# Paired splits, row sums on VectorE, gate stores on ScalarE's queue and squares summed on GpSimd

## What was changed

- The second stage splits two blocks of values with one instruction on ScalarE and one on VectorE (1024 columns in place of 512), and multiplies and splits two blocks of weights (704 columns) with one each.
- VectorE scales and adds the fetched rows with one instruction; ScalarE and GpSimd have nothing more to do with them.
- The eight stores of the last gates go from SyncE's queue to ScalarE's, right after the last gate block, ahead of the gelu of step 119 and of the rounding of `u` for step 121.
- GpSimd adds the eight blocks of squares into `h[:, 0]`, and TensorE makes one matmul against ones, except for the first norm of layer 0 (and the last norm, which has code of its own).
- VectorE's second stage is unrolled in layer 1 too.

```diff
@@ scalar: gates @@
                     nc.scalar.copy(g_all[:, :, 8 * g + 4:8 * g + 8], two_halves(g)[:, 0]).then_inc(half_rdy.sem, 1)
+                if tb + 1 == TB:
+                    act.wait_ge(tq_evac.sem, tq_evac.at(l, NQ))
+                    act.wait_ge(gq_evac.sem, gq_evac.at(l, NQ))
+                    for piece in range(PIECES):
+                        keys = slice(piece * (NK // PIECES), (piece + 1) * (NK // PIECES))
+                        act.dma_start(gate_dram[keys, :, ORDER[tb] * P:(ORDER[tb] + 1) * P].rearrange("a b t -> b a t"), g_all[:, keys]) \
+                            .then_inc(g_st[piece].sem, 16)
                 last_gelu(GATES_END[tb])
@@ sync @@
-                if n == 0:
-                    gates_made(TB - 1)
-                    for piece in range(3):
-                        store_gates(TB - 1, piece)
...
-            for piece in range(3, PIECES):
-                store_gates(TB - 1, piece)
@@ gpsimd @@
+        def squares_added(N):
+
+            pool.wait_ge(sq_rdy.sem, N * KC + 1)
+            for k in range(1, KC):
+                pool.wait_ge(sq_rdy.sem, N * KC + (k + 1))
+                if k > 1:
+                    pool.wait_ge(sa_rdy.sem, (N - 1) * (KC - 1) + (k - 1))
+                nc.gpsimd.tensor_tensor(h[:, 0], h[:, 0], h[:, k], ALU.add).then_inc(sa_rdy.sem, 1)
@@ tensor @@
-                for k in range(KC):
-                    scaled_columns(0, pj_bank(0), k, 0, g1_hi, g1_lo, pj_mm)
-                    if k == 0:
-                        pe.wait_ge(xa_evac.sem, xa_evac.at(l, sum_bank(2 * l) + 1 - KC))
-                    sums(2 * l, (k,))
+                projection(0)
+                pe.wait_ge(xa_evac.sem, xa_evac.at(l, sum_bank(2 * l) + 1 - KC))
+                sums(2 * l)
@@ scalar: second stage @@
-                act.wait_ge(v_mm.sem, M + 1)
-                nc.scalar.copy(v_hi[:, n % 4], wring[:, tile].rearrange("p k n -> p (k n)")
-                               [:, (n % G) * 512:(n % G + 1) * 512]).then_inc(vhi_rdy.sem, 1)
+                act.wait_ge(v_mm.sem, M + 2)
+                nc.scalar.copy(v_hi[:, n % 4:n % 4 + 2].rearrange("p a n -> p (a n)"), wring[:, tile].rearrange("p k n -> p (k n)")
+                               [:, (n % G) * 512:(n % G + 2) * 512]).then_inc(vhi_rdy.sem, 2)
@@ vector: second stage @@
+            def w_mult(B, buf, b):
+
+                if B:
+                    dve.wait_ge(wlo_rdy.sem, l * NB + B)
+                V.tensor_tensor(w32[:, :, 0:TD], act2[:, buf, b:b + 2, 0:TD], gate2[:, buf, b:b + 2, 0:TD], ALU.mult).then_inc(w32_rdy.sem, 2)
...
+            def expert_row(s):
+
+                b, pair = s % V_RING, vr_ld[s // 2 % V_PAIRS]
+                dve.wait_ge(pair.sem, pair.at(l, 32 * (s // V_RING + 1)))
+                if s == 0:
+                    dve.wait_ge(sel_rdy.sem, sel_rdy.at(l, NSG - 1))
+                    V.tensor_scalar(acc_s[:], v_rows_s[:, b], w_s[:, s:s + 1], None, ALU.mult).then_inc(as_rdy.sem, 1)
+                else:
+                    dve.wait_ge(as_rdy.sem, as_rdy.at(l, s))
+                    V.scalar_tensor_tensor(acc_s[:], v_rows_s[:, b], w_s[:, s:s + 1], acc_s[:], ALU.mult, ALU.add) \
+                        .then_inc(as_rdy.sem, 1)
```

More of the change, by code:

```diff
@@ L278, in build @@
     sq_rdy = S("sq_rdy", 2 * KC)
+    sa_rdy = S("sa_rdy", 2 * (KC - 1))
     sum_mm = S("sum_mm", 2)
@@ L360, in build @@
     vr_ld = [S(f"vr_ld{i}", 32 * len(range(i, SLOTS // 2, V_PAIRS))) for i in range(V_PAIRS)]
-    vs_rdy = S("vs_rdy", SLOTS)
     sel_rdy = S("sel_rdy", NSG - 1)
@@ L625, in load_rows @@
                 .then_inc(vr_ld[s // 2 % V_PAIRS].sem, 16)
[L627 to L634, removed]
         def load_mod(n):
@@ L654, in next_modulation @@
             pool.sem_inc(next_mods_rdy.sem, 1)
+        def squares_added(N):
[5 more added lines that the diff above has]
+                nc.gpsimd.tensor_tensor(h[:, 0], h[:, 0], h[:, k], ALU.add).then_inc(sa_rdy.sem, 1)
         for l in range(DEPTH):
+            if l:
+                squares_added(2 * l)
             pool.wait_ge(xa_evac.sem, xa_evac.at(l, 0))
@@ L686, in _ @@
             pool.sem_inc(pool_passed.sem, 1)
+            squares_added(2 * l + 1)
             pool.wait_ge(h_rdy.sem, h_rdy.at(l, 4))
@@ L735, in _ @@
                     load_rows(l, n + 1)
-                n, rest = divmod(at_ - V_FIRST - 1, V_EVERY)
-                if rest == 0 and 0 <= n < SLOTS:
-                    expert_row(l, n)
             if l == 0:
@@ L748, in _, with sums @@
             pe.sem_inc(sig.sem, sig.credit)
[L750 to L756, removed]
+        def sums(N):
+            if N == 0:
+                for k in range(KC):
+                    pe.wait_ge(sq_rdy.sem, k + 1)
+                    last = nc.tensor.matmul(ps[:, sum_bank(N), 0:T], ones, h[:, k], start=(k == 0), stop=(k == KC - 1))
+            else:
+                pe.wait_ge(sa_rdy.sem, N * (KC - 1))
+                last = nc.tensor.matmul(ps[:, sum_bank(N), 0:T], ones, h[:, 0], start=True, stop=True)
+            last.then_inc(sum_mm.sem, 1)
         pe.wait_ge(const_ld.sem, 16)
@@ L761, in _ @@
             if l == 0:
-                sums(0, range(KC))
+                sums(0)
             def tile_in(n):
@@ L833, in output_columns @@
                     last.then_inc(xo_mm.sem, 1)
-                    if m >= 2:
-                        sums(2 * l + 1, (m - 2,))
             def queries(m):
@@ L841, in queries @@
                     scaled_columns(SP_WQ0 + m, pq_bank(m), k, 1, g2_hi, g2_lo, pq_mm)
-                    if m == 0 and k >= KC - 2:
-                        sums(2 * l + 1, (k,))
+                if m == 0:
+                    sums(2 * l + 1)
             def values_turned(i):
@@ L1302, in v_hi_step, with w_hi_step @@
                 act.wait_ge(w_ld[tile].sem, (i + (l * FILLS + (W_PER[l] + U_PER) // WR + 1 + lap)) * 16)
-                act.wait_ge(v_mm.sem, M + 1)
-                nc.scalar.copy(v_hi[:, n % 4], wring[:, tile].rearrange("p k n -> p (k n)")
-                               [:, (n % G) * 512:(n % G + 1) * 512]).then_inc(vhi_rdy.sem, 1)
-            def w_hi_step(B, at_, p):
-                act.wait_ge(w32_rdy.sem, l * NB + (B + 1))
+                act.wait_ge(v_mm.sem, M + 2)
+                nc.scalar.copy(v_hi[:, n % 4:n % 4 + 2].rearrange("p a n -> p (a n)"), wring[:, tile].rearrange("p k n -> p (k n)")
+                               [:, (n % G) * 512:(n % G + 2) * 512]).then_inc(vhi_rdy.sem, 2)
+            def w_hi_step(B, at_):
+                act.wait_ge(w32_rdy.sem, l * NB + (B + 2))
                 cols = slice(0, T if isinstance(B, int) and B == 0 else TD)
-                nc.scalar.copy(w_hi[:, at_, cols], w32[:, p, cols]).then_inc(whi_rdy.sem, 1)
+                nc.scalar.copy(w_hi[:, at_:at_ + 2, cols], w32[:, :, cols]).then_inc(whi_rdy.sem, 2)
             plain = NB - 8 - 8 * GATES_END[-1]
@@ L1319, in _ @@
                 if s == 7:
-                    w_hi_step(0, 0, 0)
-                    w_hi_step(1, 1, 1)
+                    w_hi_step(0, 0)
                 hidden_step(NB // 8 - 1, s, split=s < 7, gelu=s > 0 or plain > 0)
[L1323 to L1326, removed]
+                if s == 6:
+                    v_hi_step(0, 0)
+            w_hi_step(2, 2)
             last_gelu(NB // 8)
             def unit_step(i, n, last_units):
-                if not (last_units and n >= 4 * G - 2):
+                if n % 2 == 0 and not (last_units and n >= 4 * G - 2):
                     v_hi_step(i, n + 2, (n + 2) // (4 * G))
-                if n % 2 == 0 and not (last_units and n >= 2 * G):
+                if n % 4 == 0 and not (last_units and n >= 2 * G):
                     b = n // 2 + G
-                    w_hi_step(i * (2 * G) + b, b % (2 * G), b % 2)
+                    w_hi_step(i * (2 * G) + b, b % (2 * G))
                 at_ = i * (4 * G) + n
[L1338 to L1342, removed]
                 if l == 0:
@@ L1863, in v_lo_step @@
                 n = n % (4 * G)
[L1864 to L1876, removed]
+                dve.wait_ge(vhi_rdy.sem, M + 2)
+                V.tensor_tensor(v_lo[:, n % 4:n % 4 + 2].rearrange("p a n -> p (a n)"), wring[:, n // G].rearrange("p k n -> p (k n)")
+                                [:, (n % G) * 512:(n % G + 2) * 512],
+                                v_hi[:, n % 4:n % 4 + 2].rearrange("p a n -> p (a n)").bitcast(F32),
+                                ALU.subtract).then_inc(vlo_rdy.sem, 2)
@@ new lines, in w_mult, with w_lo_step @@
+            def w_mult(B, buf, b):
+                if B:
+                    dve.wait_ge(wlo_rdy.sem, l * NB + B)
+                V.tensor_tensor(w32[:, :, 0:TD], act2[:, buf, b:b + 2, 0:TD], gate2[:, buf, b:b + 2, 0:TD], ALU.mult).then_inc(w32_rdy.sem, 2)
+            def w_lo_step(B, at_):
+                dve.wait_ge(whi_rdy.sem, l * NB + (B + 2))
```

(25 more changed lines are left out.)

## The computation

```python
def _layer(x, mods, params, attend):
    ...
    h = _rmsnorm(x, g1) * (1 + sc1) + sh1
    ...
    x = x + gt1 * (y @ w_out_l)
    h = _rmsnorm(x, g2) * (1 + sc2) + sh2
    x = x + gt2 * _peer(h, wq_l, sk_l, u_l, v_l)

def _peer(x, w_q, sub_keys, u, v):
    ...                       # top 16 of 128 x 128 keys per head: experts, gates
        h = jax.nn.gelu(jnp.einsum('tkd,td->tk', u[ec], xc))
        return jnp.einsum('tk,tkd->td', gc * h, v[ec])
```

## The kernel as it stood

| what | value |
|---|---|
| median of three runs | 2760.04 us |
| profiled execution: its own time / its span | 2767.51 us / 2765.7 us |
| busy: TensorE, VectorE, ScalarE, GpSimd | 96%, 74%, 48%, 29% |
| mean granted clock of TensorE | 0.984 |
| second stage of layer 0, 1035 to 1104 us: busy TensorE / VectorE | 68.90 / 67.97 of 69.00 us, 431 matmuls |
| second stage of layer 1, 2346 to 2415 us: busy TensorE / VectorE | 69.00 / 48.09 of 69.00 us, 430 matmuls |
| L1865 `v_lo`, 128x512, mean | 850 ns |
| L1649 `u_lo`, 128x1024, mean | 1222 ns |
| L634 `acc_s` on GpSimd, 128x1024, mean | 2581 ns |

### Its profile

How to read it: one execution, slowest core, us unless ns; L and a number is a source line. 1 busy time by engine, 2 the same in 40 slices (tenths; PEclk the granted TensorE clock), 3 DMA queues, 4 the chain that set the end, 5 groups by cost and what they waited for, 6 DMA issues and landing times.

```text
span 2765.7 us, 45861 instructions
## 1 busy us (share of the span) xinstructions
PE 2662.2 (96%) x16908; PEld 2598.5 (94%) x16908; DVE 2050.5 (74%) x4116; ACT 1332.8 (48%) x2509; POOL 813.2 (29%) x536
## 2 busy tenths in 40 slices
PE   7999999999999899999999899999999989999998
PEld 6979999999999899999998799998999989999998
DVE  3535686999895599999865457779988846677765
ACT  3444543356375444444444454433745734444443
POOL 0010008677700133333201000377765001222220
PEclk8999999999999999999999899999999999999999
DMA  7383359857947989898644124797587497777772
GB/s 301 131 313 129 126 177 348 238 144 182 269 143 256 353 305 343 321 336 324 253 157 151 60 103 164 270 298 205 127 242 208 152 335 276 264 272 268 259 271 78
DMA packets 274517, 632.86 MB, mean 229 GB/s; under 512 B 43888, under 2 KB 208112, under 8 KB 229296
## 3 DMA queue, kind: packets, MB, share of 16 engines
q1 hardware_dynamic: 218880, 517.29, 53.9%
q0 software_dynamic: 55472, 113.44, 13.6%
HBM read 535.59 MB, written 94.99 MB: 228 GB/s over the span
## 4 chain that ended last, share of the span: by engine, by line
PE 65%; DVE 22%; DMA 5%; issue 3%; SPq 2%; ACT 2%; POOL 0%; POOLq 0%; ACTq 0%; DVEq 0%
PE ps L1018 21%; PE ps L959 21%; PE ps L809 11%; DVE v_lo L1865 5%; DVE u_lo L1649 3%; DVE mod_p L1915 3%; DMA act_scratch<-act_h 3%; PE ps L831 2%; DVE w L1871 2%; PE ps L983 2%; DVE w_lo L1875 1%; SPq L498 1%; PE ps L920 1%; PE ps L989 1%; PE ps L754 1%
## 5 line engine op out<-in xcount | busy, mean ns | idle before, releaser
L959 PE MATMUL ps<-h_lo,u_hi 128*128 128x352 f32 x2048 | 667.5, 326 | 30.0 <-DVE u_lo L1649 28.7
L1018 PE MATMUL ps<-w_hi,v_lo 128*128 128x352 f32 (+1 forms) x2048 | 663.9, 324 | 23.0 <-DVE v_lo L1865 22.9
L1018 PE MATMUL ps<-w_lo,v_hi 128*128 128x352 f32 x2048 | 664.7, 325 | 0.0
L1018 PE MATMUL ps<-w_hi,v_hi 128*128 128x352 f32 x2048 | 663.3, 324 | 0.0
L959 PE MATMUL ps<-h_hi,u_hi 128*128 128x352 f32 x2048 | 662.6, 324 | 0.0
L959 PE MATMUL ps<-h_hi,u_lo 128*128 128x352 f32 x2048 | 662.3, 323 | 0.0
L1865 DVE TENSOR_TENSOR v_lo<-wring,v_hi 128x512 fp32r<-128x512 f32 x512 | 435.2, 850 | 186.4 <-ACT v_hi L1304 186.2
L706 POOL DMA_INDIRECT gate_scratch<-scat_g,scat_i x256 | 439.5, 1717 | 154.2 <-issue 100.9
L1304 ACT CAST v_hi<-wring 128x512 fp32r<-128x512 f32 x512 | 308.9, 617 | 269.0 <-PE ps L1018 268.7
L959 PEld LDWEIGHTS ps<-h_lo,u_hi 128*128 128x128 f32 x2048 | 386.6, 189 | 43.1 <-DVE u_lo L1649 41.8
L1649 DVE TENSOR_TENSOR u_lo<-wring,u_hi 128x1024 fp32r<-128x1024 f32 x256 | 312.9, 1222 | 153.1 <-ACT u_hi L1236 150.4
(11 more groups left out here) (265 smaller groups left out, 3670.1 us busy)
## 6 DMA issues: line engine op xcount, KB each, us to landing
wring<-in_u_t_dram SPq DMA_DIRECT2D x128, 1024.0 KB, 5.7
wring<-in_v_t_dram SPq DMA_DIRECT2D x128, 1024.0 KB, 5.7
act_scratch<-act_h SPq DMA_DIRECT2D x256, 176.0 KB, 5.9
gate<-gate_scratch SPq DMA_DIRECT2D x64, 704.0 KB, 6.3
act<-act_scratch SPq DMA_DIRECT2D x64, 704.0 KB, 8.5
gate_scratch<-g_all SPq DMA_DIRECT2D x32, 1024.0 KB, 8.1
wring<-in_w_ada_dram SPq DMA_DIRECT2D x24, 1024.0 KB, 6.3
mod_w<-in_w_mod_dram POOLq DMA_DIRECT2D x24, 1024.0 KB, 7.2
```

The source lines that it names most:

```text
L959: last = nc.tensor.matmul(ps[:, 6 + s % 2, 0:TD], u[:, s % 2, k], hx[:, k, 0:TD], start=(k == 0 and n == 0), stop=(k == KC - 1 and n == 2))
L1018: last = nc.tensor.matmul(ps[:, half * (KC // 2) + c, cols], v[:, of % 4, d], w[:, group * G + of, cols], start=(opening and k == 0), stop ...
```

## Expected

TensorE was taken to bound the kernel, busy 96% of the span. Idles of 48 us less 26 (waits), 13 (sums) and 2 (pairs) gave +7 us, plus some us for clock and pairs: 2770 us, range 2724 to 2788 us.

## Timing with the edit

Change in run time: +0.59%.

The changed kernel took 2779.77 us (median of 17 runs, 2774.82 to 2784.42) against 2762.6 us for the kernel before in the same comparison (17 runs): a ratio of 1.0059, with a 95% interval of 1.0049 to 1.0069. By the ratio it is about 16 us slower.

The account below looks back on a forecast made before the run.

Parts of the forecast that it names:

- the eight late gate stores in ScalarE's stream: After the last gates: eight stores hold ScalarE 24.5 us, TensorE lacks `u_hi` and idles some 24 us per layer, 48 more.
- The waits given back: Loads for the second stage no longer held up on SyncE's queue: waits of 10.1 and 4.0 us go, 26 less for both layers.
- The sums of squares: In three norms, 21 of 32 matmuls leave TensorE at about 0.64 us each, 13 us less; other projections cover GpSimd's adds.
- The pairs and the rows on VectorE: Second stage: work taken off VectorE and ScalarE is off the path; only some 2 us of layer 0's waits can return.
- the caveat of the forecast: Second stage: the pairs leave a shorter lead of finished values, which may cost as much as the some 2 us gained.
- The way to the other side: ScalarE's queue takes all eight stores at 0.4 us each, nothing stalls: 2720 us; faster by over 0.3% had chance 0.34.
- The clock that the forecast left open: After TensorE's idle in each layer: possibly a lower clock, allowed for only as some us together with the pairs.

## Afterwards

### Why the prediction was right, and what it had too small

The forecast was 2770 us, slower than before, with a range of 2724 to 2788 us and a chance of 0.41 for slower by over 0.3%. It measured 2779.77 us, against 2762.6 us for the kernel before in the same comparison (2760.04 us when the forecast was made). The cause is the one that was forecast, and its net price was forecast too small.

**Main cause: the eight late gate stores in ScalarE's stream.** Five of these 1 MB stores in a row had held SyncE's queue for 13.70 us before the change; the forecast went on from there, at 3.6 us for each further one, to 24.5 us for eight on ScalarE, and to an idle of 24 us for TensorE per layer. ScalarE's queue was taken for 24.49 us, and TensorE waited 24.8 us in layer 0 and 24.8 us in layer 1 for the split `u` that ScalarE had not rounded. That this is the cause was shown from both sides: the changed kernel with the stores back on SyncE's queue took 2755.68 us, 0.9965 of the kernel before, and the kernel before with only the stores on ScalarE's queue took 2793.66 us, 1.0109 of it. The 3.6 us does not come out of the two totals that the forecast names (three stores in 9.17 us and five in 13.70 us are 2.3 us apart per store); it is what the last two of the five took in the trace before, 3.62 and 3.67 us.

**The waits given back** were forecast at 26 us for both layers: 10.1 us for `v_lo` and 4.0 us for `u_lo` in layer 0, 9.2 and 2.7 us in layer 1. The two for `v_lo` went, and with them the second stage took 499.4 us in either layer in place of 510.5 and 510.3. The two for `u_lo` stood where the long idle stands now, ahead of the second stage. The second stage gained 22.0 us, 2.7 us more than its two waits. Part of this can be the clock: behind the wait of 10.1 us TensorE's granted clock was 0.50, the lower of its two levels (1.2 GHz), and 17 matmuls started 0.29 us apart in place of 0.16, from 915.75 to 920.90 us, which cost 2.4 us; in layer 1 it was 21 matmuls and 2.9 us. No run takes this apart. The gain is real and smaller than its price.

**The sums of squares** were forecast at 13 us: 21 matmuls of 0.64 us each, as read where TensorE made them without a pause. The changed kernel with these sums put back on TensorE took 2792.39 us, 0.37% or about 10 us more than the changed kernel, with intervals that leave the size open. The traces do not settle it either. From the second stage of layer 0 to the last gates of layer 1, where 14 of the matmuls go, three kernels with GpSimd's adds took 800.2, 795.1 and 798.9 us, and three without them 805.4, 802.7 and 805.5: 6.5 us less in the mean. The last gates of layer 0, with the other 7 ahead of them, started at 845.7, 842.2 and 846.5 us with the adds and at 849.1, 852.7 and 852.5 without: 6.6 us less. That is 13 us together, but the changed kernel and the one before alone give 8.6. One thing was not foreseen: the adds were to be covered by other projections, but at the start of layer 1 the changed kernel's TensorE waited 1.6 us for the scaled input `g_lo` and 0.2 us for the last add.

**The pairs and the rows on VectorE** were said to be off the path, with at most 2 us to gain and a shorter lead that might cost as much. One remainder of 1024 columns took 1224 ns in place of twice 850. From 966 to 1380 us the busy time of TensorE, its weight loads, VectorE, ScalarE and GpSimd (and granted clock, DMA share, GB/s) was, before and after:

```profile
966.00:1380.00 414.00, 413.25 (x2577) 411.73 (x2576) 400.45 (x612) 198.55 (x352) 135.53 (x84) 1.00 0.85 315
966.00:1380.00 414.00, 414.00 (x2571) 414.00 (x2571) 359.05 (x434) 150.67 (x161) 55.25 (x55) 1.00 0.86 318
```

Nothing came of the 41 us of VectorE. The second stage with pairs took 499.4 us in either layer, and 498.2 and 498.0 us in the kernel before with the stores alone moved, where its loads came as early. So the 2 us that the sum took off were instead some 2.6 us added, close to the caveat of the forecast; two other pairs of kernels give 4.6 and 4.4 us. Why the pairs cost anything was not found, and they were not separated from the rows or from the unrolled loop of layer 1.

**The way to the other side**, that ScalarE's queue would take all eight stores at 0.4 us each, did not happen: only the first did (0.42 us), the second took 1.90 us and the other six about 3.66 us each.

**The gap.** The sum was +7 us and the measurement about +16. By the timed runs the stores cost 26 us on top of the rest of the change (1.0059 against 0.9965) and 30 us alone (1.0109), where the forecast had 48 - 26 = 22 us; the rest gained 10 us (0.9965, with an interval of 4 to 15 us), where it had 13 + 2 = 15 us. So the term that was too small is the net price of the stores, by 4 to 8 us, and the gain of the rest was perhaps too large, by about 5. The traces show only a part of this. The two idles are 1.6 us longer than forecast. The clock that the forecast left open took 1.7 us behind the idle of layer 0 (12 matmuls from 875.17 to 878.84 us, 3.67 us in place of 12 x 0.161) and 2.1 us in layer 1, less than the kernel before lost behind its own waits for `v_lo` (2.4 and 2.9 us). What is left is a few us, and single profiled executions differ by as much: the last gates of layer 0 came 3.6 us apart in two kernels that do the same up to there. Its cause stays open.

### What to carry to other kernels

A store that is issued from a compute engine's stream is part of that stream. Here, from the third store in a row on, ScalarE stood for as long as the DMA engines took for one (3.66 us per MB). So read from the trace how long such issues took in a row elsewhere, and compare it with the work that the consumers have in hand. Spreading the issues over eight steps won back about 20 us and not the 40 to 50 that were hoped for, since the DMA engines had no room beside the other transfers (share 1.02). On SyncE's queue, ahead of the loads of the second stage, the same stores cost TensorE waits of 10.1 and 9.2 us, and that was no worse: 0.9965 of the kernel before, against 0.9985 spread, with intervals that overlap. Taking work off an engine that TensorE hardly waits for won nothing here, though it was 41 us of VectorE's time in one stage.
